# A decoder trunk on one Trainium2 core: some expert rows added by TensorE through a diagonal of weights, and weight low parts made by VectorE alone

## The chip, the cores and the metric

One core of one Trainium2 chip runs the whole program. The metric is the device time of one execution in microseconds (us). The times of the kernel before are 3512.95, 3510.34 and 3512.21 us, median 3512.21 us.

## The reference, cut to what matters

256 tokens of width 2048 pass through two layers. Each layer is an attention mixer (sliding-window attention in layer 0, differential attention in layer 1), a residual with a layer norm, a PEER expert retrieval, and again a residual with a layer norm. All is float32.

```python
def peer_ffn(x, w_q, subkeys, u, v):        # per chunk of 128 tokens
    q = (xc @ w_q).reshape(T, P_HEADS, 2, P_HALF)
    sc = jnp.einsum('thcd,hckd->thck', q, subkeys)
    s_top, i_top = lax.top_k(sc, P_TOPK)     # 16 of 128 keys on either side
    ...                                      # 16 x 16 candidates, best 16 per head
    g = jax.nn.softmax(best, axis=-1).reshape(T, P_HEADS * P_TOPK)
    e = experts.reshape(T, P_HEADS * P_TOPK) # 8 heads x 16 = 128 experts per token
    ue = u[e]; ve = v[e]
    act = gelu(jnp.einsum('ted,td->te', ue, xc))
    return jnp.einsum('te,ted->td', g * act, ve)

x = layer_norm(ALPHA * x + mix, ...)
x = layer_norm(ALPHA * x + peer_ffn(x, ...), ...)
```

There are 128 x 128 = 16384 experts per layer. The last einsum is a sum over 128 gathered rows of v per token, each with its own weight.

## The kernel before, in words

Tokens lie in the partitions, as T = 2 tiles (t = 0, 1) of 128. The program is written by hand as five engine programs that meet at semaphores; each engine works in the order of its own program.

**Projections in attention and for the first query group.** Weights come in half chunks of 128 x 1024 float32 (512 KB) by SP's queue into four slots `raw`. Each half chunk that is "split" (all of qkv and wo, and the first of the four groups of the query projection) is turned into a high part `w_hi` by ScalarE (L548, 128x1024) and a low part `w_lo = raw - w_hi`. The low part is shared: GpSimd makes its first 512 columns (`low_part`, L448, `POOL_KK = 1`) and VectorE the other 512 (`low_part`, L1073). TensorE then multiplies three products (L814, L815, L816) out of high and low parts. It waits for `hi_done`, `lo_pool` and `lo_dve`; SP waits for the same three before it loads the slot anew. Two low parts are made per chunk, one ahead of `norm`, `move` and `bias` on VectorE and one behind them.

**The softmax steps.** Attention has 16 steps per layer, spread over the chunks of the projections. VectorE's `norm` (L1153 and L1154 in layer 0, L1158 and L1159 in layer 1, then L1156, L1161, L1164) scales the exponentials of the step before, `bias` (L1131, L1136 and small ones) prepares the next, and ScalarE's `exps` (L619) takes the exponential.

**The experts.** After routing, GpSimd gathers rows of u by indirect DMAs (L468), and VectorE multiplies each with x (L1281). Then the sum over rows of v is done in two ways at once. The first 1024 columns (VG) of each v row are gathered (L486, 128 x 1024 per gather, one row per token) and VectorE adds each gathered row with its weight into PSUM (`add_rows`, L1325), 128 gathers for each of the two tiles. The other 1024 columns go through all experts densely: `all_experts` (L995) multiplies v blocks, loaded by SP (L403), with the tokens' weights spread over all experts. Those spread weights are made per tile in 16 batches of 8 tokens: one-hot matrices (ScalarE L674, L678; VectorE L1311 with the weights), eight small matmuls by TensorE (L980), and two copies by ScalarE (L695).

**The stretch of the change.** For tile 1 the spreading (`spread_weights`, `move_spread`) runs beside VectorE's first 64 rows of tile 0: VectorE's program is, for b in 0..15, `weighted_hots(l, b)` (8 instructions) and then `add_rows` of 4 rows. In this stretch the gathers use eight slots, four of `vring` and four of `vblk` (`VWIDE` = 8, for the first `NWIDE` = 56 rows of tile 0), later four. The dense part starts when the last batch is spread. GpSimd's gather waits until the row eight before it has been added (`vslot_clear`, `vslot_free`); SP starts to load v blocks into `vblk` when the 56 rows are added (L400). `onehot` has two buffers: the one-hots of batch b wait for the matmuls of batch b - 2 (`spread_done`), and the matmuls of batch b wait for the copies of batch b - 1 (`spread_moved`).

Of the kernel before, what the change touches and what calls it, by code (L numbers as in the profile page):

```python
# [15 lines left out]
P = 128  # L16
# [11 lines left out]
def decoder_trunk(nc, x, a_w_qkv, a_sinks, a_w_o, b_w_qkv, b_lambda_q1, b_lambda_k1, b_lambda_q2, b_lambda_k2,  # L28
# [22 lines left out]
    POOL_KK = 1  # L51
# [36 lines left out]
    VWIDE, NWIDE = 2 * VRING, 56  # L88
    assert NWIDE % VWIDE == 0
# [63 lines left out]
    with ExitStack() as ctx:  # L153
# [99 lines left out]
        lo_pool = sem("lo_pool")  # L253
        lo_dve = sem("lo_dve")
# [44 lines left out]
        vslot_free = sem("vslot_free")  # L299
        vblk_in = [sem(f"vblk_in{r}") for r in range(VRING)]  # L300
# [67 lines left out]
        def _(sp):  # L368
# [3 lines left out]
            for l in range(DEPTH):  # L372
                for i, (name, col, q, _g) in enumerate(STREAM[l]):
                    src = W[name, l].rearrange("(q k p) n -> q p k n", p=P, k=KK)[q]
                    for half in range(2):
                        h = 2 * (C0[l] + i) + half
                        if h >= SLOTS:

                            if is_split(h - SLOTS):
                                sp.wait_ge(hi_done, splits(h - SLOTS + 1))  # L380
                                sp.wait_ge(lo_pool, splits(h - SLOTS + 1))
                                sp.wait_ge(lo_dve, splits(h - SLOTS + 1))
# [15 lines left out]
                sp.wait_ge(vslot_free, l * JOBS + NWIDE + VWIDE)  # L398
# [16 lines left out]
        def _(pool):  # L415
# [57 lines left out]
            def gather_v(l, t, n, it=0):  # L473
# [4 lines left out]
                for r in range(RING):  # L478
# [5 lines left out]
                    pool.wait_ge(vslot_free, it * (2 * RING) + vslot_clear(l, j))  # L484
# [7 lines left out]
            for l in range(DEPTH):  # L492
# [8 lines left out]
                for i in range(1 if l else 0, WQ_SLOT[l] + CH):  # L501
                    low_part(l, i, 0)
                    low_part(l, i, 1)
                    if i == WQ_SLOT[l]:
                        for t in range(T):
                            norm_share(2 * T * l + t, t, gb1)
# [20 lines left out]
                if l + 1 < DEPTH:  # L527

                    low_part(l + 1, 0, 0)
                    low_part(l + 1, 0, 1)  # L530

        @block.scalar
        def _(a):
# [126 lines left out]
            def move_spread(l, t):  # L660
# [37 lines left out]

                weigh_hot(0, 0, 0)
# [82 lines left out]
        def _(pe):  # L782
# [180 lines left out]
            def spread_weights(l, t):  # L963
# [7 lines left out]
                with pe.Fori(0, TB // 2) as it:  # L971
                    for buf in range(2):
                        for half in range(2):
                            if half == 0:
                                pe.wait_ge(hot2_ready, it * 2 + g0 + buf + 1)
# [468 lines left out]
```

## Time and profile before

| what | value |
|---|---|
| median of 3 runs | 3512.21 us |
| the profiled execution | 3501.12 us |
| its span, first to last instruction | 3499.3 us |
| busy: PE, DVE, POOL, ACT | 63%, 75%, 54%, 25% |
| mean granted TensorE clock | 0.795 |
| HBM read over the span | 312 GB/s |

In the profile PE is TensorE's matmuls and PEld its weight loads, DVE is VectorE, ACT is ScalarE, POOL is GpSimd and SP is the queue of plain DMAs. A granted clock of 1.00 is 2.4 GHz and 0.50 is 1.2 GHz. In the span the stages are: attention and query projection of layer 0 to about 370 us, its dot products with u to 1076 us, the stretch of the change to 1194 us, the dense part to 1655 us, and then the same again for layer 1 to the end. A float32 matmul on plain float32 operands has two records in the trace.

### The profile page before, as it was taken

The numbers are of one execution on the slowest core, as the hardware profiler recorded it, in microseconds if no ns is written. First come the engines' busy times: TensorE is split into PE (matmuls) and PEld (weight loads), VectorE is DVE, ScalarE is ACT, GpSimd is POOL, SyncE is SP. The second block draws the span as 40 slices with busy tenths as digits, with TensorE's granted clock in tenths as the row PEclk, the third lists the DMA queues.
The fourth block names the chain that finished last, engine by engine and source line by source line (L and its number), as shares of the span: only waits on it lengthen the run. The fifth ranks groups of instructions, "written<-read, shape, count | busy, mean of one in ns | idle before, by whom it ended". The sixth has DMA issues, their size and how long they took to land.

```text
span 3499.3 us, 38344 instructions
## 1 busy us (share of the span) xinstructions
PE 2221.7 (63%) x11644; PEld 1973.9 (56%) x11644; DVE 2620.9 (75%) x3726; ACT 890.2 (25%) x1977; POOL 1892.5 (54%) x1334
## 2 busy tenths in 40 slices
PE   7888990013203699997899998970013104799995
PEld 7767880013103688886888877860013104788884
DVE  3754899999999755556466655899999999655556
ACT  3543000039504300000445532000059306200000
POOL 4335676666786443343644444676666785344443
PEclk9999995555555799998899999995555555799997
DMA  6344998999999899998544453998999998999996
GB/s 213 109 127 126 359 407 342 386 384 386 398 422 326 315 373 361 370 385 324 179 151 151 134 162 117 405 403 358 381 382 387 399 421 298 327 376 374 374 382 243
DMA packets 260471, 1094.89 MB, mean 313 GB/s; under 512 B 25728, under 2 KB 26368, under 8 KB 193280
## 3 DMA queue, kind: packets, MB, share of 16 engines
q0 software_dynamic: 147456, 805.37, 58.8%
q1 hardware_dynamic: 110880, 283.15, 23.6%
q10 hardware_dynamic: 2016, 4.93, 0.4%
q8 instruction: 56, 0.92, 0.1%
q14 instruction: 63, 0.52, 0.0%
HBM read 1090.73 MB, written 2.10 MB: 312 GB/s over the span
## 4 chain that ended last, share of the span: by engine, by line
DVE 45%; DMA 23%; PE 16%; issue 8%; POOL 5%; ACT 2%; POOLq 0%; DVEq 0%; SPq 0%; ACTq 0%
DVE ring L1281 24%; DMA vring<-in_peer_v_dram,idxs 19%; DVE ps L1325 7%; PE ps L814 5%; PE ps L815 5%; PE ps L816 5%; DMA ring<-in_peer_u_dram,idx 4%; POOL ring L468 3%; DVE onehot L1311 2%; ACT prob L619 1%; DVE topi L1216 1%; DVE pos L1216 1%; POOL vring L486 1%; ACT w_hi L548 1%; DVE top L1213 1%
## 5 line engine op out<-in xcount | busy, mean ns | idle before, releaser
L468 POOL DMA_INDIRECT ring<-in_peer_u_dram,idx x512 | 984.8, 1923 | 464.5 <-issue 210.6
L1281 DVE CUSTOM_DVE_ANT_0 ring<-ring,xt 128x2048 f32<-128x2048 f32 x512 | 1144.8, 2287 | 48.5 <-DMA ring<-in_peer_u_dram,idx 46.8
L1325 DVE SCALAR_TENSOR_TENSOR ps<-vring,act,ps 128x1024 f32<-128x1024 f32 x456 | 587.6, 1289 | 412.7 <-DMA vring<-in_peer_v_dram,idxs 402.7
L995 PE MATMUL ps<-spread,vblk 128*128 (+1 forms) x4096 | 888.5, 380 | 1.4 <-ACT spread L695 1.4
L995 PEld LDWEIGHTS ps<-spread,vblk 128*128 128x128 f32 x4096 | 780.9, 191 | 108.8 <-ACT spread L695 1.9
L486 POOL DMA_INDIRECT vring<-in_peer_v_dram,idxs x456 | 438.1, 961 | 611.8 <-DVE ps L1325 520.0
L448 POOL TENSOR_TENSOR w_lo<-raw,w_hi 128x512 fp32r<-128x512 f32 x216 | 353.9, 1643 | 423.1 <-ACT w_hi L548 403.3
L968 PE MATMUL ps<-ident,pickf 128*128 128x128 f32 x8 | 2.8, 449 | 773.5 <-DVE act L1299 773.5
L980 PE MATMUL ps<-onehot 128*128 128x128 f32 x1024 | 237.3, 425 | 330.0 <-ACT spread L695 201.1
L968 PEld LDWEIGHTS ps<-ident,pickf 128*128 128x128 f32 x8 | 1.2, 204 | 774.3 <-DVE act L1299 774.3
L980 PEld LDWEIGHTS ps<-onehot 128*128 128x128 f32 x1024 | 220.3, 327 | 347.6 <-ACT onehot L688 227.3
L1073 DVE TENSOR_TENSOR w_lo<-raw,w_hi 128x512 fp32r<-128x512 f32 x216 | 166.7, 778 | 307.6 <-ACT w_hi L548 307.1
L548 ACT CAST w_hi<-raw 128x1024 fp32r<-128x1024 f32 x216 | 224.9, 1046 | 246.4 <-PE ps L816 225.8
L814 PE MATMUL ps<-xT_hi,w_hi 128*128 128x256 f32 x928 | 270.6, 292 | 16.2 <-DVE w_lo L1073 13.2
L815 PE MATMUL ps<-xT_lo,w_hi 128*128 128x256 f32 x928 | 265.2, 286 | 0.0
L816 PE MATMUL ps<-xT_hi,w_lo 128*128 128x256 f32 x928 | 265.0, 286 | 0.0
L674 ACT ACTIVATE onehot<-iota_keys,pickT 128x128 f32<-128x128 f32 x768 | 231.3, 392 | 0.1
L771 ACT COPY vout<-ps 128x512 f32<-128x512 f32 x8 | 4.1, 600 | 888.7 <-PE ps L995 888.7
L835 PE MATMUL ps<-xT_hi,raw 128*128 128x256 f32 x768 | 228.4, 379 | 0.0
L835 PE MATMUL ps<-xT_lo,raw 128*128 128x256 f32 x768 | 228.4, 379 | 0.0
L814 PEld LDWEIGHTS ps<-xT_hi,w_hi 128*128 128x128 f32 x928 | 180.6, 195 | 23.1 <-issue 17.8
L815 PEld LDWEIGHTS ps<-xT_lo,w_hi 128*128 128x128 f32 x928 | 181.0, 195 | 0.1
(159 smaller groups left out, 2859.7 us busy)
## 6 DMA issues: line engine op xcount, KB each, us to landing
vblk<-in_peer_v_dram SPq DMA_DIRECT2D x256, 512.0 KB, 6.6
raw<-in_b_w_qkv_dram SPq DMA_DIRECT2D x96, 512.0 KB, 3.7
raw<-in_peer_w_q_dram SPq DMA_DIRECT2D x64, 512.0 KB, 10.1
raw<-in_a_w_qkv_dram SPq DMA_DIRECT2D x40, 512.0 KB, 3.8
raw<-in_a_w_o_dram SPq DMA_DIRECT2D x32, 512.0 KB, 3.8
raw<-in_b_w_o_dram SPq DMA_DIRECT2D x32, 512.0 KB, 4.1
ring<-in_peer_u_dram,idx POOLq DMA_INDIRECT x512, 10.0
vring<-in_peer_v_dram,idxs POOLq DMA_INDIRECT x456, 6.9
```

Source lines behind the costliest of these rows:

```text
L448: pool.tensor_tensor(w_lo[:, r, 0:share, :], raw[:, r, 0:share, :], w_hi[:, r, 0:share, :].bitcast(F32), ALU.subtract).then_inc(lo_pool, 1)
L468: pool.indirect_dma_start(out=ring[:, r, :], out_offset=None, in_=peer_u.rearrange("l e d -> (l e) d"), in_offset=bass.IndirectOffsetOnAxi ...
L486: pool.indirect_dma_start(out=vslot(j), out_offset=None, in_=peer_v.rearrange("l e (h d) -> (l e h) d", d=VG), in_offset=bass.IndirectOffs ...
L548: a.copy(w_hi[:, h % SLOTS], raw[:, h % SLOTS]).then_inc(hi_done, 1)
L814: pe.matmul(out_ap, s_hi, m_hi, start=start, stop=False, skip_group_check=True)
L815: pe.matmul(out_ap, s_hi, m_lo, start=False, stop=False, skip_group_check=True)
L816: return pe.matmul(out_ap, s_lo, m_hi, start=False, stop=stop, skip_group_check=True)
L835: last = pe.matmul(ps[:, lo + b // 2, (b % 2) * 256:(b % 2) * 256 + 256], raw[:, r, kk, b * P:(b + 1) * P], x_[:, k, :].bitcast(F32), star ...
L980: last = pe.matmul(ps[:, 4 + half, q * P:(q + 1) * P], onehot[:, buf, 0, 4 * half + q, :], onehot[:, buf, 1, 4 * half + q, :], start=True, ...
L995: last = pe.matmul(ps[:, c // 2, (c % 2) * T * P:(c % 2 + 1) * T * P], vblk[:, r, c * P:(c + 1) * P], spread[:, :, at_, :], start=first an ...
L1281: v.tensor_tensor_reduce(ring[:, r, :], ring[:, r, :], xt[:, t, :], 1.0, 0.0, ALU.mult, ALU.add, act[:, t, col:col + 1]).then_inc(slot_fre ...
L1325: v.scalar_tensor_tensor(out=acc, in0=vslot(j), scalar=act[:, t, bass.ds(it * stride + col + r, 1)], in1=acc, op0=ALU.mult, op1=ALU.add).t ...
```

## The change

`POOL_KK`, GpSimd's `low_part` and the two semaphores `lo_pool` and `lo_dve` go; VectorE makes the whole low part of 128x1024 in one instruction and counts `lo_done`. GpSimd's program keeps its shares of the layer norms and the gathers.

Of the first 56 rows of tile 0, each fourth one (columns 3, 7, ... 55, `PE_ROWS` = 14 rows) is no longer added by VectorE. For batch b < 14 of tile 1's spreading, ScalarE makes a 128x128 diagonal of the row's weights (`make_diag`: the identity times the weight of each token) in one of four buffers that lie in the tile `cand`, and TensorE, behind the eight matmuls of its batch, multiplies that diagonal with the gathered row in two matmuls of 512 columns, accumulated over the 14 rows in PSUM banks 0 and 1. VectorE adds that sum once, with `ALPHA` times x, behind the four rows of batch 14; so `add_half` for that half of tile 0 uses 1.0 in place of `ALPHA`. The dense part, which needs the same banks, waits for that addition (`pe_rows_merged`). The waits for slots are counted apart for VectorE (`vslot_free`) and TensorE (`pe_slot_free`). For tile 1 the loops over batches of ScalarE and TensorE are written out; for tile 0 they stay loops.

```diff
-            def low_part(l, i, half):                       # GpSimd
-                ...
-                pool.tensor_tensor(w_lo[:, r, 0:share, :], raw[:, r, 0:share, :],
-                                   w_hi[:, r, 0:share, :].bitcast(F32), ALU.subtract).then_inc(lo_pool, 1)
...
-                v.tensor_tensor(w_lo[:, r, POOL_KK:HK, :], raw[:, r, POOL_KK:HK, :],
-                                w_hi[:, r, POOL_KK:HK, :].bitcast(F32), ALU.subtract).then_inc(lo_dve, 1)
+                v.tensor_tensor(w_lo[:, r], raw[:, r], w_hi[:, r].bitcast(F32), ALU.subtract).then_inc(lo_done, 1)
...
+        def on_pe(j):
+            return j < NWIDE and j % VRING == VRING - 1
+        def vslot_clear(l, j):
+            earlier = j - (VWIDE if j < NWIDE + VRING else VRING)
+            if earlier >= 0 and on_pe(earlier):
+                return pe_slot_free, pe_rows(l, earlier) + 1
+            return vslot_free, dve_rows(l, max(earlier + 1, 0))
...
-                sp.wait_ge(vslot_free, l * JOBS + NWIDE + VWIDE)
+                sp.wait_ge(vslot_free, dve_rows(l, NWIDE))
+                sp.wait_ge(pe_slot_free, pe_rows(l, NWIDE))
...
+                def make_diag(b):                           # ScalarE
+                    if b < PE_ROWS:
+                        col = VRING * b + VRING - 1
+                        if b >= 4:
+                            a.wait_ge(pe_slot_free, l * PE_ROWS + b - 3)
+                        a.mul(diag(b), ident[:], act[:, 0, col:col + 1]).then_inc(diag_ready, 1)
+                if t:
+                    for b in range(TB):
+                        weigh_hot(b % 2, b, 0)
+                        make_diag(b)
+                        if b:
+                            move_batch(b - 1, 0)
...
+                for b in range(TB):                         # TensorE, tile 1
+                    batch(b % 2, b // 2)
+                    if b < PE_ROWS:
+                        row = VRING * b + VRING - 1
+                        pe.wait_ge(diag_ready, l * PE_ROWS + b + 1)
+                        pe.wait_ge(*vslot_in(l, row))
+                        for h in range(VG // GROUP):
+                            last = pe.matmul(ps[:, h, :], diag(b), vslot(row)[:, h * GROUP:(h + 1) * GROUP],
+                                             start=b == 0, stop=b == PE_ROWS - 1)
+                        last.then_inc(pe_slot_free, 1)
...
+                pe.wait_ge(pe_rows_merged, l + 1)           # ahead of all_experts
...
                     add_rows(l, 0, b * VRING, VRING)        # VectorE; skips rows that are on_pe
+                    if b == PE_ROWS:
+                        v.wait_ge(pe_slot_free, pe_rows(l, NWIDE))
+                        xs = xt[:, 0, 0:VG]
+                        v.scalar_tensor_tensor(out=xs, in0=xs, scalar=ALPHA,
+                                               in1=ps[:, 0:2, :].rearrange("p b n -> p (b n)"), op0=ALU.mult,
+                                               op1=ALU.add).then_inc(pe_rows_merged, 1)
```

## Rows read from the trace of the kernel before

**Rows 1.** Windows: length; PE, PEld, DVE, ACT, POOL busy (instructions); PEclk; DMA share; GB/s.
```profile
85.00:237.00 152.00, 128.19 (x889) 106.08 (x890) 104.83 (x271) 77.02 (x208) 46.12 (x31) 0.97 0.35 107
1094.03:1181.39 87.36, 44.11 (x192) 40.87 (x192) 86.09 (x146) 55.90 (x133) 43.94 (x52) 0.64 0.85 284
...
1130.43:1137.71 7.28, 3.78 (x16) 3.48 (x16) 7.17 (x14) 4.66 (x12) 3.75 (x5) 0.50 0.87 290
...
1203.00:1638.00 435.00, 435.00 (x2017) 382.95 (x2016) 239.96 (x188) 0.00 (x0) 175.55 (x205) 1.00 0.98 370
1755.00:2060.00 305.00, 276.89 (x1834) 249.36 (x1834) 197.95 (x352) 147.42 (x272) 128.59 (x82) 0.95 0.45 140
2880.00:3000.00 120.00, 52.15 (x227) 48.00 (x227) 116.58 (x190) 69.98 (x167) 66.38 (x69) 0.60 0.88 304
```

**Rows 2.** Chain that ended last, by line, in 1090 to 1185 us.
```profile
by line: DVE ps L1325 53.9%; DVE onehot L1311 28.7%; issue 18.8%; DVEq L1324 0.3%; POOLq L485 0.0%
```

**Rows 3.** Timeline of one batch: start us, us, engine, line, operation, shapes, count [idle before].
```profile
1130.39 2.20 DVE L1311 TENSOR_SCALAR onehot<-iota_keys,pickT 128x128 f32<-128x128 f32 x8
1131.29 0.94 POOL L486 DMA_INDIRECT vring<-in_peer_v_dram,idxs  x1 [0.39 <-issue]
1131.60 3.48 PEld L980 LDWEIGHTS ps<-onehot 128*128 128x128 f32 x16 [3.79 <-DVE onehot L1311]
1131.61 3.78 PE L980 MATMUL ps<-onehot 128*128 128x128 f32 x16 [3.50 <-DVE onehot L1311]
1132.52 5.25 DVE L1325 SCALAR_TENSOR_TENSOR ps<-vblk,act,ps 128x1024 f32<-128x1024 f32 x4
1133.80 0.59 ACT L695 COPY spread<-ps 128x512 f32 x1 [1.47 <-PE ps L980]
1134.60 0.94 POOL L486 DMA_INDIRECT vblk<-in_peer_v_dram,idxs  x1 [2.37 <-DVE ps L1325]
1135.51 0.59 ACT L695 COPY spread<-ps 128x512 f32 x1 [1.12 <-PE ps L980]
1135.92 0.94 POOL L486 DMA_INDIRECT vblk<-in_peer_v_dram,idxs  x1 [0.39 <-issue]
1137.67 2.20 DVE L1311 TENSOR_SCALAR onehot<-iota_keys,pickT 128x128 f32<-128x128 f32 x8
1138.46 1.15 ACT L678 ACTIVATE onehot<-onehot,one 128x1024 f32<-128x1024 f32 x1
1143.27 2.44 ACT L674 ACTIVATE onehot<-iota_keys,pickT 128x128 f32<-128x128 f32 x8
```

**Rows 4.** The end of the dense part in layer 0, timeline.
```profile
1638.68 2.05 ACT L771 COPY vout<-ps 128x512 f32<-128x512 f32 x4 [444.50 <-PE ps L995]
1651.98 2.72 DVE L1325 SCALAR_TENSOR_TENSOR ps<-vring,act,ps 128x1024 f32<-128x1024 f32 x2 [0.66 <-DMA vring<-in_peer_v_dram,idxs]
1654.74 1.22 DVE L1334 SCALAR_TENSOR_TENSOR xt<-xt,ps 128x1024 f32<-128x1024 f32 x1
```

**Rows 5.** DVE's groups by form, 85 to 237 us: xcount, busy us, mean ns.
```profile
L1073 DVE TENSOR_TENSOR w_lo<-raw,w_hi 128x512 fp32r<-128x512 f32 x31 | 21.4, 692 | 38.5 <-ACT w_hi L548 38.5
L1153 DVE TENSOR_TENSOR rd<-rs,sk 128x4 f32<-128x4 f32 x15 | 18.6, 1241 | 0.0
L1156 DVE TENSOR_SCALAR prob<-prob,rd 128x256 f32<-128x256 f32 x32 | 14.7, 519 | 0.3
L1136 DVE TENSOR_REDUCE mx<-prob 128x4 f32<-128x1024 f32 x8 | 9.8, 1220 | 0.3
L1139 DVE TENSOR_TENSOR mx<-mx,sink 128x4 f32<-128x4 f32 x15 | 2.5, 165 | 0.5
```

**Rows 6.** Chain that ended last, by line, in 85 to 237 us.
```profile
by line: ACT prob L619 14.4%; issue 10.4%; DVE rd L1153 10.0%; ACT w_hi L548 9.3%; DVE prob L1131 8.2%; DVE prob L1156 7.7%; DVE mx L1136 7.3%; DVE w_lo L1073 5.9%; PE ps L814 3.5%; PE ps L815 3.0%; PE ps L816 2.9%; DVE oT_lo L1174 2.6%; AC
```

**Rows 7.** Timeline of a step in layer 1.
```profile
1804.64 0.69 DVE L1073 TENSOR_TENSOR w_lo<-raw,w_hi 128x512 fp32r<-128x512 f32 x1 [2.49 <-ACT w_hi L548]
1804.68 4.26 POOL L448 TENSOR_TENSOR w_lo<-raw,w_hi 128x512 fp32r<-128x512 f32 x3 [6.46 <-PE ps L816]
1805.45 1.03 DVE L1159 TENSOR_SCALAR rd<-rd,sm 128x2 f32<-128x2 f32 x1
1806.52 2.58 DVE L1161 TENSOR_SCALAR prob<-prob,rd 128x256 f32<-128x256 f32 x2
1840.94 0.21 DVE L1144 TENSOR_SCALAR nm<-mx 128x4 f32<-128x4 f32 x1
```

**Rows 8.** Chain that ended last, by line, in 1755 to 2060 us.
```profile
by line: PE ps L814 19.9%; PE ps L815 19.1%; PE ps L816 19.0%; ACT prob L619 5.5%; DVE prob L1161 4.0%; PE ps L892 3.5%; PE ps L935 3.3%; ACT w_hi L548 3.1%; DVE rd L1159 3.1%; issue 2.9%; DVE prob L1131 2.9%; PE ps L909 2.7%; DVE mx L1136 
```

**Rows 9.** Timeline in layer 0: three multiplications of `norm` with no wait.
```profile
114.26 0.87 DVE prob L1156 x3
```

**Rows 10.** DMA issues, 1090 to 1180 us: count, median us to landing.
```profile
vblk<-in_peer_v_dram,idxs POOLq DMA_INDIRECT x24, 5.4
vring<-in_peer_v_dram,idxs POOLq DMA_INDIRECT x24, 5.5
```

**Rows 11.** Waits in 1690 to 2120 us: who waited for whom, total us, times, longest.
```profile
ACT w_hi L548 <- DMA raw<-in_b_w_qkv_dram: 2.3, 1, 2.3
```

More of the change, by code:

```diff
@@ L88, in decoder_trunk @@
     VWIDE, NWIDE = 2 * VRING, 56
+    PE_ROWS = NWIDE // VRING
     assert NWIDE % VWIDE == 0
@@ L499, in early @@
                         gather_u(l, row)
[L501 to L506, printed above, removed]
+                for t in range(T):
+                    norm_share(2 * T * l + t, t, gb1)
                 pool.wait_ge(routed, ROUTES * l + 1)
@@ L970, in spread_weights, with batch @@
                 g0 = TB * (T * l + t)
[L971 to L975, printed above, removed]
-                            pe.wait_ge(hot1_weighed, it * 4 + 2 * (g0 + buf) + half + 1)
-                            pe.wait_ge(spread_moved, it * 4 + 2 * (g0 + buf) + half + 1)
-                            for q in range(4):
-                                last = pe.matmul(ps[:, 4 + half, q * P:(q + 1) * P],
-                                                 onehot[:, buf, 0, 4 * half + q, :],
-                                                 onehot[:, buf, 1, 4 * half + q, :], start=True, stop=True)
-                            last.then_inc(spread_done, 1)
+                def batch(buf, it):
+                    for half in range(2):
+                        if half == 0:
+                            pe.wait_ge(hot2_ready, it * 2 + g0 + buf + 1)
+                        pe.wait_ge(hot1_weighed, it * 4 + 2 * (g0 + buf) + half + 1)
+                        pe.wait_ge(spread_moved, it * 4 + 2 * (g0 + buf) + half + 1)
+                        for q in range(4):
+                            last = pe.matmul(ps[:, 4 + half, q * P:(q + 1) * P],
+                                             onehot[:, buf, 0, 4 * half + q, :],
+                                             onehot[:, buf, 1, 4 * half + q, :], start=True, stop=True)
+                        last.then_inc(spread_done, 1)
@@ new lines, in spread_weights @@
+                if t == 0:
+                    with pe.Fori(0, TB // 2) as it:
+                        for buf in range(2):
+                            batch(buf, it)
+                    return
+                for b in range(TB):
[8 more added lines that the diff above has]
+                        last.then_inc(pe_slot_free, 1)
@@ L1331, in add_half @@
                 if half == 0:
-                    v.wait_ge(vslot_free, l * JOBS + (t + 1) * PICKS + VWIDE)
-                ins = v.scalar_tensor_tensor(out=xs, in0=xs, scalar=ALPHA, in1=vsum(t), op0=ALU.mult, op1=ALU.add)
+                    v.wait_ge(vslot_free, dve_rows(l, (t + 1) * PICKS))
+                    v.wait_ge(pe_rows_merged, l + 1)
+                ins = v.scalar_tensor_tensor(out=xs, in0=xs, scalar=ALPHA if half or t else 1.0, in1=vsum(t), op0=ALU.mult, op1=ALU.add)
                 if half == 0:
```

41 lines of the change are left out of this document (20 added, 21 removed).

## The prediction

> **What bounds the kernel now.** I read the windows by stage first [rows 1]. In 1094 to 1181 us, twelve batches of the stretch in which tile 1 is spread, VectorE is busy 86.1 of 87.4 us, PE 44.1, ACT 55.9, POOL 43.9, at a DMA share of 0.85 and a granted clock of 0.64; layer 1 has the same stretch. The reader is to see one full engine. The chain of this stretch holds VectorE's row additions (54%), its one-hots (29%) and issue time, and nothing else [rows 2]. In the dense part PE is busy 435 of 435 us at clock 1.00 [rows 1]: whatever starts it earlier starts all of it earlier. Its end is not PE's: PE's last block is done at 1638.7, the last rows are added at 1654.7 behind gathers [rows 4]; both have a fixed amount of work from the start of the dense part on. In the attention stretches PE is busy 128 of 152 us (layer 0, its 16 softmax steps) and 277 of 305 (layer 1) [rows 1]. In layer 0 the chain runs through ScalarE's exponentials and VectorE's small operations, PE holds only some 10% of it [rows 6]; in layer 1 PE has near 70% and softmax steps cut in [rows 8].
>
> **Rows given to TensorE.** A batch now takes 7.28 us on VectorE, from hots at 1130.39 to hots at 1137.67 [rows 3]: 2.13 us until the additions start and 5.15 for four of them, 1.287 each. Without one addition 5.99 is left. Fourteen batches: 14 x 1.287 = 18.0 us per layer. Added on VectorE: one merge of 128x1024 with PSUM, like L1334's 1.22 us [rows 4], ahead of the one-hots of batch 15 and so on the path to the dense part. It waits for the diagonal product of batch 13, a batch earlier, so I give that wait nothing; if PE lags by more than a batch it costs what PE lags. Net 16.8 us per layer, if nothing else needs more than 5.99 us per batch.
>
> ScalarE has 2.44 + 1.15 + two copies of 0.59 = 4.77 us [rows 3]. The diagonal is one more operation of 128x128, of which eight take 2.44, so 0.31: 5.08, and its waits of 1.47 and 1.12 us for PE [rows 3] are slack, since they end with PE's matmuls. POOL: four gathers of 0.94 with 0.39 between are 5.3 us, with its small addition for every second batch (no row of its own in this count; the gap before a first gather, 2.37 [rows 3], holds it) at most 5.6. Its idle time of 2.4 us is nearly used up, but it stays below 5.99. Gathers land in 5.4 to 5.5 us [rows 10], and a row has two batches, 12 us, from its issue to its use: slack of 6 us, or 2 if POOL is late by 4. Bytes: four gathers of 512 KB in 5.99 us are 350 GB/s, where the dense part moves 370 [rows 1]. If DMA stopped at 340 GB/s the batch would be 6.2 us, 5 us more in both layers; I keep that for the range.
>
> TensorE is the near one. Its eight matmuls are 16 records, 3.78 us at half clock [rows 3]. The trace shows no 128x512 float32 matmul. The nearest are the dense ones, 128x256: 2017 records in 435 us at full clock [rows 1], 0.216 us each. Two matmuls of 512 columns are four records of twice that, estimate 1.73 us at full clock, 3.45 at half. From below, four records of the present length would be 0.86; from above, 3.45 with the half-clock one-hots gives 7.23 us per batch. At full clock both together are about 1.9 + 1.7 = 3.6. So the batch is 5.99 at 2.4 GHz and up to 7.23 at 1.2 GHz, and at 7.23 nothing is gained. I take the value near 6: with PE busy 3.78 of 7.28 us the clock is already granted at 0.64, between the levels, and where PE is busy nearly all the time the rows show 0.95 to 1.00 [rows 1]. A PE that falls behind is busy all the time, and then it should catch up; VectorE waits only for the matmuls of two batches before. I charge 0.1 us per batch for lags: 16.8 - 1.4 = 15.4 us per layer, 30.8 in all.
>
> The Trainium skill ("TensorE: Matmul & The Clock Gate", section "What's actually happening") says that the throttled clock is the default and that activity releases it. By that rule the diagonals bring the release themselves and the sum stands; by the stretch's own clock of 0.64 as a constant a batch would be (3.6 x 1.0) / 0.64 = 5.6 us of PE work, also under 5.99; only a clock that stays at 0.50 undoes it.
>
> SP's wait at L400 now names PE's rows too; PE's 14th row is done a few us later against the batch than VectorE's addition was, while two batches (14.6 us) and the merge still lie before the first block is needed, and loads land sooner than that. Writing out the loops costs ScalarE and PE nothing that I can see. In the dense part and behind it all moves with its start. Queued behind PE's new waits (the diagonal, the row's landing) are the matmuls of the next batch and through them ScalarE's copies; this is the slower case below.
>
> **Low parts by VectorE alone.** Each low part on VectorE grows from 128x512, 0.69 us, to 128x1024, which I take at 1.22 like the reduction of as many elements [rows 5]: + 0.53. There are 216; where VectorE waits for the high part (38.5 us idle in 152 [rows 5]) this is hidden. On the chain in layer 0 the low part has 5.9% of 152 us = 9.0 us, 13 of them: + 6.9 us. In layer 1 I take one per softmax step that is on the chain, nine: + 4.8. The first low part of each layer's stream stands alone ahead of PE, 0.53 each, about 1 more: + 12.7 us in all.
>
> Against that, VectorE stalls behind GpSimd's low part. L1153 works on four elements per partition and takes 1.24 us, L1139 on as many 0.165 [rows 5]; L1159 on two takes 1.03, L1144 0.21 [rows 7]; both stand right behind a GpSimd low part. The multiplication L1161 starts at 1806.52 and lasts 2.58 for two, while GpSimd's third low part ends at 1804.68 + 4.26 = 1808.94 [rows 7]; three unstalled ones of half that size take 0.87 [rows 9]. Gone in layer 0: L1153 is 10.0% of 152 us [rows 6], 15.2, or 12 of 1.24, each shorter by 1.07: 12.9. L1156 averages 519 ns against an unstalled 290 [rows 5, 9]: 32 x 0.23 = 7.3, three quarters on the chain: 5.5. In layer 1: L1159 is 3.1% of 305 us [rows 8], 9.5, nine times: 9 x 0.85 = 7.6. L1161 is 4.0%, 12.2 us [rows 8], against 9 x 0.6: 6.8. Sum 32.8, net 20. PE cuts part of it off where it is next late (in layer 0 it has 24 us of idle time for 11.5 of gain): I take four fifths, 16 us. From both sides: nothing relieved, + 12.7; all relieved, - 20 and perhaps a few more where the low part comes earlier. The raw slots come free 1.2 us after the high part in place of up to 1.8; loads were waited for only 2.3 us in 430 [rows 11], so that brings nothing, and slower release behind `bias` is hidden by the same slack.
>
> The row alone shows a stall beside GpSimd's instruction, not its cause. The Trainium skill ("SBUF — State Buffer", section "SBUF: two separate sides") calls the port pair that VectorE and GpSimd share "an exclusive lock, not a bandwidth split". By it all of the 32.8 us goes with the GpSimd instructions; if the small operations were slow for a reason of their own, such as waiting for ScalarE's sums, the low parts would cost their + 12.7.
>
> **Sum.** The profiled execution took 3501.12 us: 3501.1 - 30.8 - 16 = 3454. The median of the runs is 11.1 us above that execution; from it, 3512.2 - 46.8 = 3465.4, so I say 3466.
>
> **The rivals.** (A) TensorE paces the stretch at 1.2 GHz: 7.23 us per batch, gain 14 x 0.05 - 1.22, nothing; the time is 3512 + 1 - 16 = 3497. For it: a clock of 0.50 over the batch shown [rows 1]. Against: the grant rises where PE is busy. (B) No relief in attention: the low parts cost 12.7 and the stretch gains 31: 3494. For it: VectorE is on the chain in layer 0. Against: rows 7, a stall that ends where GpSimd ends. (C) Slower: PE's in-order waits make a loop. PE stands at a diagonal or a row that has not landed, the next batch's matmuls stand behind it, ScalarE's copies behind these, and a handoff of 1.12 us [rows 3] comes on top of PE's half-clock work: 7.23 + 1.12 = 8.35 us per batch. That is 14 x 1.07 + 1.22 = 16.2 us more per layer, 32.4 in all, and with - 16 from attention 3529. It ends above the kernel before from a batch of 7.76 us on: (16 / 2 - 1.22) / 14 = 0.48 over 7.28. Against it: diagonals are made ahead by four buffers, and rows land with slack [rows 10].
>
> **How the numbers follow.** Forecast 63%, its own range 3455 to 3482; A 12%, B 13%, C 7%; the last 5% go to more than the forecast's gain in attention. The predicted time is 3466. The range 3450 to 3498 takes in A and B at their values and leaves out C and part of the rest. A measurement here tells some 0.2%, 7 us, from no change: faster 0.90, same 0.03 (between B and C), slower 0.07.
>
> **What would show it.** Right: hots of L1311 repeat every 6.0 to 6.2 us in the stretch, VectorE still full, granted clock above 0.64, the dense part starts some 15 us earlier against the stretch's start and has its length unchanged; L1153 and L1159 near 0.2 us, L1073 at 1.22; layer 0's attention shorter by 8 or more, layer 1's by 6 or more. Wrong: VectorE idle for PE at L1311 (A, C), PE waiting for rows of `vring` or `vblk` (C), or L1153 still above 1 us (B).

## The result and the profile after

The changed kernel takes 3427.18 us (median of 4 runs, 3420.43 to 3431.71) against 3511.28 for the kernel before (4 runs, 3508.41 to 3512.95): a ratio of 0.976, 95% interval 0.9742 to 0.9777. The forecast was 3466, its range 3450 to 3498. The direction was right; the gain of 84 us is 1.8 times the 47 of the sum, and the time lies below the range.

Lengths of the stages come from the profiled executions, cut at the first layer-norm statistics of each norm, at the clearing of VectorE's sum in PSUM, and at the first dense matmul. These are the marks of the kernel after (line, engine, operation, count: shortest, median, longest ns, first and last start in us, forms):

```profile
L1120 DVE BATCH_NORM_AGGREGATE mv<-stats x8: 253/258/264, 288.8 to 3404.1; 128x2 f32<-128x24 f32 x8
L1333 DVE MEMSET ps<- x2: 912/912/912, 1064.8 to 2840.4; 128x1024 f32 x2
L1027 PE MATMUL ps<-spread,vblk x4096: 379/379/792, 1163.3 to 3382.7; 128*128 x189, 128*128 128x256 f32 x7
```

So attention of layer 0 ends at 288.8, the spreading stretch starts at 1064.8 and the dense part at 1163.3 us. For all kernels of this study, in us, with the layers marked 0 and 1 (the routing and the dot products are left out: 773.6 to 777.4 in every one):

| kernel | attention 0 | spreading 0 | dense 0 | attention 1 | spreading 1 | dense 1 | span | median of runs |
|---|---|---|---|---|---|---|---|---|
| before | 303.6 | 116.1 | 468.3 | 459.8 | 116.1 | 464.1 | 3499.3 | 3511.3 |
| after | 288.8 | 98.5 | 465.6 | 434.9 | 98.7 | 464.6 | 3424.8 | 3427.2 |
| e1_rows_only | 303.2 | 98.6 | 468.0 | 462.3 | 98.4 | 471.1 | 3473.9 | 3470.3 |
| e2_low_only | 289.9 | 115.7 | 464.5 | 436.6 | 116.2 | 466.4 | 3462.4 | 3467.3 |
| e3_beside | 310.6 | 98.8 | 464.8 | 465.5 | 98.7 | 471.2 | 3483.2 | 3476.2 |
| e4_norm_first | 282.2 | 98.6 | 469.5 | 429.0 | 98.6 | 464.9 | 3415.9 | 3413.7 |
| e5_filler | 305.3 | 116.0 | 471.8 | 453.8 | 116.2 | 462.3 | 3496.2 | 3501.9 |
| e6_half_low | 284.5 | 98.7 | 470.4 | 428.8 | 98.4 | 463.2 | 3418.9 | 3422.1 |
| e7_lows_last | 280.4 | 98.9 | 462.7 | 424.9 | 98.6 | 466.8 | 3404.0 | 3405.2 |
| e8_more_rows | 288.5 | 95.8 | 472.6 | 437.8 | 94.4 | 466.4 | 3426.5 | 3426.5 |
| e9_alone_subnorm | 304.1 | 116.2 | 473.2 | 449.8 | 116.2 | 466.7 | 3498.0 | 3499.7 |
| e10_alone_norm3 | 304.6 | 115.9 | 471.0 | 453.6 | 116.2 | 468.2 | 3500.7 | 3500.3 |
| e11_last_and_more | 277.6 | 97.4 | 476.2 | 425.9 | 94.1 | 479.6 | 3425.3 | 3407.8 |

The span fell by 74.5 us: 35.0 in the two spreading stretches (17.6 and 17.4), 39.7 in the attentions (14.8 and 24.9), and on balance nothing elsewhere. Kernels whose attention has the same program differ by 1 to 3 us there (303.6, 303.2 and 305.3; 434.9, 436.6 and 437.8), and dense parts with the same program by up to 11 (462.3 to 473.2), e11 left out. Each stage length comes from one execution. A difference in attention or spreading is read more finely from its stage than from the whole, but one of 1 to 3 us says little.

Windows of the kernel after, columns as in [rows 1]: attention of layer 0, the stretch of the change, one batch of it, the dense part, and projections with softmax steps in layer 1.

```profile
81.00:225.00 144.00, 133.52 (x935) 110.50 (x936) 102.72 (x279) 79.09 (x211) 0.00 (x0) 0.98 0.39 118
1088.00:1160.00 72.00, 48.94 (x225) 33.42 (x226) 70.91 (x133) 54.42 (x133) 43.60 (x51) 0.91 0.96 357
1101.62:1107.51 5.89, 3.85 (x20) 2.54 (x20) 5.82 (x13) 4.95 (x13) 4.05 (x6) 1.00 1.02 408
1161.00:1623.00 462.00, 447.68 (x2067) 393.22 (x2067) 257.83 (x202) 4.42 (x7) 184.93 (x215) 0.98 0.97 365
1700.00:1950.00 250.00, 246.43 (x1740) 225.66 (x1739) 166.77 (x294) 133.35 (x234) 0.00 (x0) 1.00 0.53 162
```

Against [rows 1] the reader is to see a batch of 5.89 us where it was 7.28, with VectorE still full (70.91 of 72.00) and a granted clock of 0.91 over the stretch where it was 0.64; and in attention an empty POOL column and a PE with 10.5 us left idle of 144 where it was 24 of 152.

The batch in the timeline of the kernel after, to be laid beside [rows 3], and the merge:

```profile
1101.62 2.13 DVE L1342 TENSOR_SCALAR onehot<-iota_keys,pickT 128x128 f32<-128x128 f32 x8
1102.83 2.14 PE L995 MATMUL ps<-onehot 128*128 128x128 f32 x16 [1.62 <-issue]
1103.12 0.39 ACT L706 ACTIVATE cand<-ident,act 128x128 f32<-128x128 f32 x1
1103.67 3.93 DVE L1358 SCALAR_TENSOR_TENSOR ps<-vring,act,ps 128x1024 f32<-128x1024 f32 x3
1104.80 1.88 PE L1012 MATMUL ps<-vring,cand 128*128 128x512 f32 x4
1107.51 2.20 DVE L1342 TENSOR_SCALAR onehot<-iota_keys,pickT 128x128 f32<-128x128 f32 x8
...
1156.43 1.21 DVE L1444 SCALAR_TENSOR_TENSOR xt<-xt,ps 128x1024 f32<-128x1024 f32 x1
```

The one-hot matmuls take 2.14 us where they took 3.78 at half clock, the row's product 1.88 in four records (estimate 1.73), the merge 1.21 (1.22). The hots of the first fourteen batches follow one another by 5.89 to 5.96 us in layer 0. In the waits of 1080 to 1160 us PE stood for a row 2.4 us in all (waiting engine and line, releaser: total us, times, longest):

```profile
PE ps L1012 <- DMA vblk<-in_peer_v_dram,idxs: 1.4, 2, 1.2
PE ps L1012 <- DMA vring<-in_peer_v_dram,idxs: 1.0, 1, 1.0
```

VectorE's groups by form in layer 1, 1650 to 2065 us, kernel after (count | busy us, mean ns | idle before):

```profile
L1105 DVE TENSOR_TENSOR w_lo<-raw,w_hi 128x1024 fp32r<-128x1024 f32 x129 | 157.0, 1224 | 133.7 <-ACT w_hi L549 133.6
L1230 DVE TENSOR_TENSOR orow<-orow,subg 128x512 f32<-128x512 f32 x8 | 5.5, 692 | 0.3
L1192 DVE TENSOR_SCALAR prob<-prob,rd 128x256 f32<-128x256 f32 x16 | 4.9, 350 | 0.3
L1195 DVE SCALAR_TENSOR_TENSOR prob<-prob,rd 128x128 f32<-128x128 f32 x16 | 4.9, 348 | 0.3
L1190 DVE TENSOR_SCALAR rd<-rd,sm 128x2 f32<-128x2 f32 x16 | 3.7, 229 | 0.6
```

The same groups in the kernel before, 1690 to 2120 us:

```profile
L1073 DVE TENSOR_TENSOR w_lo<-raw,w_hi 128x512 fp32r<-128x512 f32 x126 | 100.9, 807 | 168.6 <-ACT w_hi L548 168.3 <-issue 0.2
L1159 DVE TENSOR_SCALAR rd<-rd,sm 128x2 f32<-128x2 f32 x16 | 16.7, 1047 | 0.6
L1199 DVE TENSOR_TENSOR orow<-orow,subg 128x512 f32<-128x512 f32 x8 | 12.4, 1549 | 0.3
L1161 DVE TENSOR_SCALAR prob<-prob,rd 128x256 f32<-128x256 f32 x16 | 10.8, 717 | 0.3
L1164 DVE SCALAR_TENSOR_TENSOR prob<-prob,rd 128x128 f32<-128x128 f32 x16 | 8.9, 599 | 0.3
```

The whole low part takes 1224 ns, as charged. The two-element operation fell from 1047 to 229 ns, the multiplication from 717 to 350, the last line of `norm` (L1164, 128x128) from 599 to 348, and L1199 from 1549 to 692. The last two, and VectorE's own 128x512 low parts (mean 807 ns where an unstalled one takes 0.69 us [rows 5, 7]), stand in no term of the sum.

### The profile page after: what moved, and what is told of

It is laid out like the page before. It is cut to its first block, busy times and chain, and to the rows that moved or that the text cites. A ratio compares the mean times of both kernels' runs of the same rounds, so it can differ in the third digit from the quotient of the medians.

```text
span 3424.8 us, 37525 instructions
## 1 busy us (share of the span) xinstructions
PE 2226.6 (65%) x11756; PEld 1950.0 (57%) x11756; DVE 2625.1 (77%) x3700; ACT 896.0 (26%) x2005; POOL 1521.2 (44%) x1118
## 4 chain that ended last, share of the span: by engine, by line
DVE 44%; DMA 25%; PE 14%; issue 8%; POOL 5%; ACT 2%; POOLq 0%; DVEq 0%; SPq 0%; ACTq 0%
DVE ring L1312 25%; DMA vring<-in_peer_v_dram,idxs 19%; DVE ps L1358 5%; DMA ring<-in_peer_u_dram,idx 5%; PE ps L829 5%; PE ps L830 4%; PE ps L831 4%; POOL ring L476 3%; DVE onehot L1342 1%; ACT prob L620 1%; DVE w_lo L1105 1%; DVE topi L1247 1%; DMA vblk<-in_peer_v_dram,idxs 1%; DVE pos L1247 1%; POOL vring L495 1%
## 5 line engine op out<-in xcount | busy, mean ns | idle before, releaser
L476 POOL DMA_INDIRECT ring<-in_peer_u_dram,idx x512 | 966.6, 1888 | 525.7 <-DVE act L1312 230.5
L1358 DVE SCALAR_TENSOR_TENSOR ps<-vring,act,ps 128x1024 f32<-128x1024 f32 x442 | 569.7, 1289 | 410.2 <-DMA vring<-in_peer_v_dram,idxs 401.6
L1105 DVE TENSOR_TENSOR w_lo<-raw,w_hi 128x1024 fp32r<-128x1024 f32 x216 | 262.9, 1224 | 241.3 <-ACT w_hi L549 241.1
L995 PE MATMUL ps<-onehot 128*128 128x128 f32 x1024 | 201.6, 376 | 275.4 <-ACT spread L696 200.8
L995 PEld LDWEIGHTS ps<-onehot 128*128 128x128 f32 x1024 | 186.3, 279 | 307.9 <-ACT onehot L689 227.1
L464 POOL TENSOR_TENSOR xt<-xt,gb 128x704 f32<-128x704 f32 x8 | 21.2, 2650 | 743.7 <-ACT xt L569 743.7
L549 ACT CAST w_hi<-raw 128x1024 fp32r<-128x1024 f32 x216 | 225.1, 1047 | 242.6 <-PE ps L831 230.3
## 6 DMA issues: line engine op xcount, KB each, us to landing
raw<-in_peer_w_q_dram SPq DMA_DIRECT2D x64, 512.0 KB, 10.2
```

Of the source, the lines that this page charges most:

```text
L476: pool.indirect_dma_start(out=ring[:, r, :], out_offset=None, in_=peer_u.rearrange("l e d -> (l e) d"), in_offset=bass.IndirectOffsetOnAxi ...
L995: last = pe.matmul(ps[:, 4 + half, q * P:(q + 1) * P], onehot[:, buf, 0, 4 * half + q, :], onehot[:, buf, 1, 4 * half + q, :], start=True, ...
L1105: v.tensor_tensor(w_lo[:, r], raw[:, r], w_hi[:, r].bitcast(F32), ALU.subtract).then_inc(lo_done, 1)
L1358: v.scalar_tensor_tensor(out=acc, in0=vslot(j), scalar=act[:, t, bass.ds(it * stride + col + r, 1)], in1=acc, op0=ALU.mult, op1=ALU.add).t ...
```

## The experiments

Times are medians; a ratio is to the kernel before measured beside that kernel, with its 95% interval. The medians of the kernel before in the four groups of measurements were 3511.28 (the result), 3508.01 (e1 to e4), 3508.62 (e5 to e8) and 3512.42 us (e9 to e11), so kernels of different groups are better compared by their ratios or stages.

**e1 and e2: the halves of the change, each alone.** The first is the kernel before with everything of the rows (`on_pe`, `make_diag`, `pe_slot_free`, the merge) and nothing of the low parts, the second the kernel before with everything of the low parts:

```diff
-            pool.tensor_tensor(w_lo[:, r, 0:share, :], ...).then_inc(lo_pool, 1)
-                v.tensor_tensor(w_lo[:, r, POOL_KK:HK, :], ...).then_inc(lo_dve, 1)
+                v.tensor_tensor(w_lo[:, r], raw[:, r], w_hi[:, r].bitcast(F32), ALU.subtract).then_inc(lo_done, 1)
```

> The kernel before with TensorE's rows alone; the low parts stay shared between GpSimd and VectorE. Theory 1 (the two halves of the change are independent, and the surplus over the prediction lies in attention): the stretch of tile 1's spreading shortens by 17.5 us per layer, attention stays, so about 35 us less than before, 3476. Theory 2 (part of the surplus is an interaction, such as a TensorE clock that is carried from one stage into the next): clearly less than 35 us, 3490 or more.

> The kernel before with the low parts made by VectorE alone; no rows on TensorE. Theory 1: attention of layer 0 shorter by some 15 us and of layer 1 by some 25, so about 40 to 48 us less than before, 3463 to 3471, TensorE's granted clock in layer 1's attention at 1.00 but for one dip. Theory 2 (interaction with the rows): 20 us less, as the prediction had it with 16, or less.

e1 took 3470.32 us, 0.9881 (0.9855 to 0.9906), e2 3467.26, 0.9892 (0.9865 to 0.992). By the medians that is 37.7 and 40.8 us, together 78.5 of the 84, and the product of the two ratios, 0.9774, lies within the interval of the whole change. No interaction shows, and the stages say the same (e1 has the spreading of the kernel after and the attention of the one before, e2 the reverse).

**e3: GpSimd's instruction put back, without its work.** The kernel after, where GpSimd subtracts an unused tile of 128x512 from itself beside each low part:

```diff
+            def beside_low(h_rel, l):          # GpSimd, for each half chunk
+                pool.wait_ge(hi_done, splits(h + 1))
+                ...
+                pool.tensor_tensor(cand[:].rearrange("p m k -> p (m k)"), both, both, ALU.subtract).then_inc(beside, 1)
```

> The changed kernel, and GpSimd beside each high part makes a 128x512 subtraction of a constant tile that nobody uses (results stay as they are; it is extra work). Theory 1 (VectorE stalls behind GpSimd's instruction at their shared port, and the gain is the end of these stalls): L1184 and L1190 go back from 0.16 and 0.23 us to about 1.2 and 1.0, TensorE's gaps and the clock of 0.5 behind them come back, and with the longer low part the attention is slower than in the kernel before: 3427 + 40 + 13 = 3480. Theory 2 (the gain is the earlier low part and the waits on GpSimd's count that are gone): the time stays within 5 us of 3427.

It took 3476.17 us, 0.9901 (0.9878 to 0.9924). No product waits for what the instruction makes, and all of the gain in attention is gone: it takes 310.6 and 465.5 us, 7.0 and 5.7 more than in the kernel before. The longer low parts remain, which accounts for the sign; their price by e6 is 4.3 and 6.1 us. Groups by form of e3, 85 to 245 us in layer 0 and then 1755 to 2080 in layer 1:

```profile
L1201 DVE TENSOR_TENSOR rd<-rs,sk 128x4 f32<-128x4 f32 x15 | 15.0, 1000 | 0.0
L469 POOL TENSOR_TENSOR cand<-mask 128x512 f32<-128x512 f32 x32 | 50.1, 1566 | 110.3 <-ACT w_hi L566 93.7 <-PE ps L848 11.8 <-issue 4.3
...
L1122 DVE TENSOR_TENSOR w_lo<-raw,w_hi 128x1024 fp32r<-128x1024 f32 x88 | 118.9, 1360 | 69.2 <-ACT w_hi L566 69.2
L1207 DVE TENSOR_SCALAR rd<-rd,sm 128x2 f32<-128x2 f32 x15 | 12.0, 801 | 0.5
```

The four-element operation is back at 1000 ns and the one on two elements at 801. The stall comes from GpSimd's instruction itself. The reading by which those operations are slow for a reason of their own falls, and so does the one by which the gain came from the waits on GpSimd's count that are gone. The Trainium skill ("SBUF — State Buffer", section "SBUF: two separate sides") says that of a GpSimd instruction that reads SBUF and a VectorE instruction with two SBUF inputs, the one that starts first gets the shared port pair for the whole instruction, and the other blocks. The row of L1201, which reads `rs` and `sk`, agrees.

**e6: what the longer low part costs.** The kernel after with VectorE making only the second half of each low part, 128x512. Nobody makes the first half: TensorE takes the high part in its place, so this kernel leaves the low part of those 512 columns out of its result, with as many matmuls as before:

```diff
-                        return tuple(w[:, r, kk, c0:c0 + n] for w in (w_hi, w_lo))
+                        return tuple(w[:, r, kk, c0:c0 + n] for w in (w_hi, w_lo if kk else w_hi))
...
-                v.tensor_tensor(w_lo[:, r], raw[:, r], w_hi[:, r].bitcast(F32), ALU.subtract).then_inc(lo_done, 1)
+                v.tensor_tensor(w_lo[:, r, 1:HK, :], raw[:, r, 1:HK, :],
+                                w_hi[:, r, 1:HK, :].bitcast(F32), ALU.subtract).then_inc(lo_done, 1)
```

> The changed kernel with VectorE's low part of 128x512 again (0.69 in place of 1.22 us) and no one making the other half: the products of the first 512 columns use the high part in place of the low part, so this part of the computation is changed. Theory 1 (the longer low part costs what stands on the chain, 28 to 34 us of it in 1.22 us pieces, times 0.53/1.22): attention shorter by 12 to 15 us in both layers together, 3413. Theory 2 (with the stalls gone it is hidden by TensorE): 0 to 4 us.

It took 3422.05 us, 0.9752 (0.9736 to 0.9768). This splits the net of attention. Before to e6 is the relief alone: 303.6 - 284.5 = 19.1 us in layer 0, 459.8 - 428.8 = 31.0 in layer 1. e6 to after is the price of the other 512 columns: 4.3 and 6.1, together 10.4. That is under the 12 to 15 of the first theory and over the 0 to 4 of the second. It rests on one execution of each kernel; the ratios of the whole kernels, 0.9752 and 0.976, do not tell them apart. The relief of layer 0 is near the predicted one (12.9 + 5.5 = 18.4); that of layer 1 is twice the predicted 7.6 + 6.8 = 14.4.

**e9 and e10: where layer 1's relief lies.** The kernel before, where VectorE alone makes the low parts of nine half chunks out of 216, beside the sub-norm's last multiplication L1199 (e9) or beside `norm` of the same head groups (e10); GpSimd writes one column in their place:

```diff
+    ALONE = {2 * C0[1] + 24 * g + n for g in range(3) for n in (38, 39, 40)}   # e10: (41, 42, 43)
...
+                if h in ALONE:
+                    pool.memset(idle1[:, ...], 0.0).then_inc(lo_pool, 1)
+                    return
...
+                k0 = 0 if h in ALONE else POOL_KK
```

> The kernel before; in layer 1, for each of the first three head groups, the three low parts that GpSimd makes beside the sub-norm and ahead of the bias of step 3 (half chunks 38 to 40 of the group) are made whole by VectorE. Theory 1 (what the prediction left out: in a head group the stalls of VectorE's own low parts, 3.48 for 1.38 us, and of L1199, 1.67 for 0.69, stand on the chain that ends in TensorE's gap): - 2.0 us per group and some clock with it, attention of layer 1 shorter by 6 to 9 us, 459.8 to 451 to 454. Theory 2 (only the norm's stalls count, as the prediction had it): 459 to 462.

> The kernel before; in layer 1, for each of the first three head groups, the three low parts beside the norm of step 3 (half chunks 41 to 43 of the group) are made whole by VectorE. Theory 1: L1159 falls by 0.85 and L1161 by 1.9, the low part ahead grows by 0.53, so - 2.2 us per group and some clock, attention of layer 1 shorter by 7 to 10 us, 450 to 453. Theory 2 (TensorE's gap has another cause): 459 to 462.

e9 took 3499.71 us, 0.9961 (0.9945 to 0.9977), e10 3500.28, 0.9971 (0.9957 to 0.9986). In attention of layer 1 they are shorter by 10.0 and 6.2 us, against 6 to 9 and 7 to 10 by the first theory of either, and at most 0.8 by the second. TensorE's waits for `norm` in layer 1's attention, in the kernel before, e9, e10 and the kernel after:

```profile
PE ps L909 <- DVE prob L1164: 16.9, 6, 5.4
PE ps L915 <- DVE prob L1171: 7.6, 6, 2.3
PE ps L915 <- DVE prob L1171: 10.2, 6, 3.2
PE ps L923 <- DVE prob L1195: 3.2, 3, 1.1
```

These waits shrink by 9.3 us in e9 and by 6.7 in e10, so most of both gains is this wait. No wait of TensorE for GpSimd's low part (L448) stands in the list of the kernel before. Here is the place in the timeline of the kernel before:

```profile
1793.54 4.68 POOL L448 TENSOR_TENSOR w_lo<-raw,w_hi 128x512 fp32r<-128x512 f32 x3 [4.83 <-ACT w_hi L548]
1793.70 1.67 DVE L1199 TENSOR_TENSOR orow<-orow,subg 128x512 f32<-128x512 f32 x1
1795.29 3.48 DVE L1073 TENSOR_TENSOR w_lo<-raw,w_hi 128x512 fp32r<-128x512 f32 x2
1810.07 1.11 PE L909 MATMUL ps<-ident,prob 128*128 128x128 f32 x4 [5.42 <-DVE prob L1164]
```

and in e9:

```profile
1799.69 0.69 DVE L1206 TENSOR_TENSOR orow<-orow,subg 128x512 f32<-128x512 f32 x1
1800.30 2.35 DVE L1080 TENSOR_TENSOR w_lo<-raw,w_hi 128x1024 fp32r<-128x1024 f32 x2
```

Multiplication and two low parts take 5.1 us in the kernel before and 2.95 in e9, though the low parts of e9 are twice as large. They stand ahead of `bias` of the next step, and 5.42 us of PE's idle time at the end of that chain (the row of L909) is where it is paid. So half sizes shared between the two engines were no division of the work in this place: they blocked one another. Both kinds of stall, the one that the prediction counted (e10) and the one that it left out (e9), are shown to lie on TensorE's path.

**e5: the clock behind those gaps.** The kernel before, with five matmuls of no use in the three longest of PE's waits for `norm` in layer 1:

```diff
+                if l == 1 and s in (3, 7, 11):
+                    pe.wait_ge(pt_moved, done - 1)
+                    for _ in range(5):
+                        pe.matmul(ps[:, 6, :], ident[:], mask[:].rearrange("p m k -> p (m k)"), start=True, stop=True)
                 pe.wait_ge(prob_ready, l * STEPS + s + 1)
```

> The kernel before, and in layer 1 TensorE multiplies the mask with the identity five times (128x512, nobody uses it) ahead of its wait for the norm of steps 3, 7 and 11, where it stands idle for 5.4 us each time. Theory 1 (the granted clock falls to 0.50 behind these gaps, for 3.4, 6.8 and 6.8 us, and TensorE is the bound then): the clock stays at 1.00 there and attention of layer 1 gets shorter by up to 8.5 us, 459.8 to about 452, though TensorE does more. Theory 2 (the clock behind the gaps costs nothing): 459.8 or longer.

It took 3501.86 us, 0.9984 (0.9973 to 0.9995): more work and slightly less time, by an interval that just leaves out 1. Attention of layer 1 went from 459.8 to 453.8. Windows 1700 to 2000 us, first of the kernel before:

```profile
1700.00:2000.00 300.00, 283.13 (x1993) 260.86 (x1993) 169.43 (x295) 146.55 (x249) 141.20 (x88) 0.97 0.52 161
```

and of e5:

```profile
1700.00:2000.00 300.00, 295.97 (x2066) 267.17 (x2066) 170.56 (x297) 148.31 (x250) 144.21 (x90) 1.00 0.53 163
```

The granted clock rises from 0.97 to 1.00. In the kernel before, each of the three gaps is followed by 3.4 to 6.8 us of projection matmuls at the level of 1.2 GHz, and these go. In the kernel after the gaps go of themselves, and its clock is 1.00 in 1700 to 1950 us; one dip is left later in the stage.

How much of the relief is clock can be read from TensorE's busy time in the whole attention of layer 1, here of the kernel before, e6, the kernel after and e5:

```profile
1662.50:2122.30 459.80, 418.21 (x2656) 375.54 (x2656) 262.48 (x441) 213.46 (x346) 224.13 (x134) 0.95 0.50 157
1631.00:2059.80 428.80, 407.97 (x2656) 368.33 (x2656) 214.22 (x442) 213.52 (x346) 11.00 (x4) 0.97 0.54 169
1628.90:2063.80 434.90, 408.99 (x2656) 368.28 (x2656) 283.15 (x443) 213.40 (x346) 11.01 (x4) 0.97 0.53 167
1666.70:2120.50 453.80, 422.24 (x2686) 373.43 (x2686) 261.73 (x442) 213.07 (x346) 223.79 (x134) 0.97 0.51 159
```

The same 2656 records take 418.2 us before and 408.0 in e6, and the idle time falls from 41.6 to 20.8 us. So the relief of 31.0 is 20.8 us of waiting and 10.2 us of matmuls that ran faster. In layer 0 the same reading gives 17.7 and 1.4 of 19.1, so the clock has little part there. In e5 the idle time falls by 10.0 and the busy time grows by 4.0. Its 15 extra matmuls take an estimated 14 us (two records each, of 0.47 us as in the row's product), so the others got faster by about 10 us there too. Their net is the 6.0. e5 and e9 act on the same gaps, so their gains are not to be added.

**e4 and e7: the low parts behind the softmax chain.** The kernel after, with one low part of each chunk behind `norm` (e4), and with both behind `bias` (e7):

```diff
-                    low_part(l, 2 * i + 3)
                     s3, s1, s0 = step_at(l, i - 3), step_at(l, i - 1), step_at(l, i)
                     if s1 is not None:
                         norm(l, s1)                 # e4: low_part(l, 2 * i + 3) here
...
                     if s0 is not None:
                         bias(l, s0)
+                    low_part(l, 2 * i + 3)          # e7
                     low_part(l, 2 * i + 4)
```

> The changed kernel with VectorE's norm of a softmax step ahead of the first low part of the chunk. Theory 1 (in the softmax steps the low part of 1.22 us stands on the chain ahead of norm, 11.9% of 144 us in layer 0 and 5.7% of 290 us in layer 1, together 33 us): taken off where TensorE is not busy (10.5 us idle in layer 0, some 18 in layer 1), so 8 to 25 us less than the changed kernel, 3402 to 3419. Theory 2 (TensorE then waits for the low parts that come later): no change or slower than 3427.

> The changed kernel with both low parts of a chunk behind norm, move, sub-norm and bias. Theory 1 (everything that is taken off the softmax chain counts until TensorE is full): at least as short as with norm first, attention 282 and 429 us or a few us less, 3405 to 3414. Theory 2 (low parts come too late for TensorE or for the raw slots): longer than with norm first, TensorE waits for L1105's line.

e4 took 3413.68 us, 0.9725 (0.9704 to 0.9746), e7 3405.18, 0.9707 (0.969 to 0.9723), the best of the study and some 0.5% under the kernel after by the ratios. In the kernel after the low part had become 11.9% of the chain in layer 0 (it was 5.9% [rows 6]); e7 takes 8.4 and 10.0 us out of the attentions. Its windows in layers 0 and 1:

```profile
81.00:217.00 136.00, 133.00 (x934) 110.76 (x935) 102.85 (x273) 79.08 (x211) 0.00 (x0) 0.97 0.40 128
1740.00:2010.00 270.00, 266.16 (x1728) 237.49 (x1728) 193.43 (x334) 147.24 (x255) 0.00 (x0) 1.00 0.53 168
```

PE is busy 133.0 of 136 and 266.2 of 270 us. What bounds attention now is TensorE, and an edit of VectorE's order has 3 to 4 us left in each of these windows.

**e8 and e11: more rows on TensorE.** 21 of the 56 rows in place of 14, in the kernel after (e8) and in e7 (e11):

```diff
-    PE_ROWS = NWIDE // VRING
+    ON_PE = [j for j in range(NWIDE) if j % VRING == VRING - 1 or j % VWIDE == 1]
+    PE_ROWS = len(ON_PE)
```

> The changed kernel with three of eight rows on TensorE, 21 per layer in place of 14. VectorE alone would take 5.3 us per batch. Theory 1 (VectorE was the only bound, and GpSimd with four gathers of 0.94 + 0.39 us and its addition comes next at about 5.6): spreading stretch 98.6 - 14 x 0.3 = 94 us, 9 us less in all, 3418. Theory 2 (TensorE, with 1.9 to 3.8 us of one-hots and 2.6 to 5.2 us of diagonals per batch, or DMA at 375 GB/s, comes next): 98 us or longer.

> The changed kernel with both low parts behind bias, and three of eight rows on TensorE. Theory 1 (the gains are independent, and the spreading stretch keeps its 2.8 and 4.3 us): 3405 - 7 = 3398. Theory 2 (the DMA has no more to give, and what the stretch gains the dense part gives back): 3405, within its noise.

e8 took 3426.53 us, 0.9763 (0.9744 to 0.9783), which is not told apart from the kernel after; e11 took 3407.77, 0.9702 (0.9683 to 0.9722), not told apart from e7. Seven additions are 7 x 1.29 = 9.0 us of VectorE per layer; the stretch gave 2.7 and 4.3. The stretch of e8:

```profile
1088.00:1150.00 62.00, 52.13 (x246) 33.76 (x245) 58.89 (x118) 55.68 (x139) 41.13 (x49) 0.97 1.00 385
```

and who waited there for rows (1080 to 1155 us):

```profile
PE ps L1016 <- DMA vblk<-in_peer_v_dram,idxs: 7.6, 5, 2.0
DVE ps L1362 <- DMA vring<-in_peer_v_dram,idxs: 6.2, 4, 3.9
```

The DMA share is 1.00 at 385 GB/s. VectorE, busy 58.9 of 62 us, is no longer full: it now waits for rows, and those 6.2 us are near what the stretch of layer 0 fell short of 9.0. That the gathers are slow for want of DMA bandwidth, and not because eight slots or GpSimd's issues hold them back, is not shown. The few us won in the stretch do not reach the total. In e11's profiled execution the dense parts are longer (476.2 and 479.6 where e7 has 462.7 and 466.8), but that execution took 3427.14 us where its other four took 3406.98 to 3408.81. Why the total does not gain stays open.

## Why the prediction was right or wrong, point by point

- **The batch without one addition** was forecast at 5.99 us, charged as 6.09 with lags; it measured 5.89 to 5.96. VectorE stayed the only full engine and PE's lags cost nothing: 35.0 us in two layers where the sum had 30.8.
- **TensorE's clock** was the disputed point of the stretch, and rises as argued: 0.91, in the batch shown 1.00. A (the stretch paced at 1.2 GHz) is out. The Trainium skill ("TensorE: Matmul & The Clock Gate", section "What's actually happening") says that activity releases the clock; the rise from 0.64 to 0.91 agrees.
- **C**, the loop through PE's in-order waits, did not appear: 2.4 us of waits for rows in 80. SP's wait, ScalarE's 5 us of work and POOL's gathers stayed under the batch, as costed.
- **The longer low parts** cost 4.3 + 6.1 = 10.4 us (e6 to after); the sum had 12.7.
- **Relief in layer 0** was 19.1, the sum had 18.4. That it is so near is in part luck. The term for L1156 set 519 ns, the mean of 128x256, against 290, which the prediction itself calls half that size. The kernel after takes 349 for 128x256, so the term is 32 x 0.17 x 3/4 = 4.1 in place of 5.5.
- **Relief in layer 1 is the step that failed.** The mechanism was right and B is out (e3), but the term was mis-sized: 14.4 against 31.0. It counted only the waiting behind L1159 and L1161, the two lines that it took from the chain. Waiting fell by 20.8 us; the term left out that VectorE's own low parts, L1199 and L1164 stalled too (for the first two e9 shows that it reaches TensorE). And it had nothing for the clock, though each gap of PE was followed by matmuls at 1.2 GHz: 10.2 us. A row for the first omission stood in the trace of the kernel before: L1073 at 807 ns in layer 1, where it has 692 in layer 0 [rows 5]. How the 6.4 us of waiting that are missing divide among those lines is open.
- **The discount of one fifth**, for PE being next late, took off 4 us that the runs do not show. PE had idle time left after the change too (10.5 of 144 us), which e7 then used.
- **The shift of 11.1 us** to the median was wrong. It took the distance between the profiled execution and the median as a property of the kernel. In the later measurements runs of the kernel before lie between 3499 and 3523 us, so its profiled 3501.1 was at their low end, while the profiled 3426.6 of the kernel after is its median within 1 us. On the execution's own time the forecast was 3454, 27 us over the measured 3426.6: 17 from the relief (16.6 of it layer 1's), 4 from the discount, 4 from the spreading, 2 from the low parts. The shift adds the rest of the 39.
- **The range** ended at 3450, though 5% was given to more relief than costed. The bound from above, all relieved, went over the counted lines alone. A real one would have been every VectorE instruction that ran beside one of GpSimd, against its mean without, and the matmuls at 1.2 GHz behind each gap.

## What to carry to other kernels

When an engine leaves a shared port, sum the stalls over every instruction of the other engine that overlapped it (its mean beside against its mean alone), its own share of the split work first, and not only over the lines that the chain names. When a chain that feeds TensorE gets shorter, add what the granted clock gives back behind each gap that closes. After work has moved to an engine, look where it stands in that engine's order: here the moved low parts were best behind the softmax chain (e7), and that took another 18.4 us out of the attentions.

## What the runs showed of the hardware that was not expected

- With an unused GpSimd instruction of 128x512 beside each low part (1566 ns on average), VectorE's operation on four elements per partition takes 1000 ns where it takes 156 in the kernel after, and the kernel is 49 us slower though its data is not touched (e3).
- GpSimd is slowed down as well. In the page of the kernel after, GpSimd's issue of an indirect DMA takes 1888 ns in the dot products with u and 961 in the sums over v:

```profile
L476 POOL DMA_INDIRECT ring<-in_peer_u_dram,idx x512 | 966.6, 1888 | 525.7 <-DVE act L1312 230.5
L495 POOL DMA_INDIRECT vring<-in_peer_v_dram,idxs x456 | 438.4, 961 | 595.5 <-DVE ps L1358 507.8
```

  In the timeline the same line L476 needs 0.94 us as soon as VectorE has left its multiplications for the routing:

```profile
528.32 2.28 DVE L1312 CUSTOM_DVE_ANT_0 ring<-ring,xt 128x2048 f32<-128x2048 f32 x1
529.51 1.91 POOL L476 DMA_INDIRECT ring<-in_peer_u_dram,idx  x1 [0.30 <-issue]
530.53 0.87 DVE L1244 MAX8 top<-sc 128x8 f32<-128x128 f32 x4
531.72 0.94 POOL L476 DMA_INDIRECT ring<-in_peer_u_dram,idx  x1 [0.30 <-issue]
```

  That it is the same lock is argued from the first point; no run here changed it.
- Fifteen matmuls of no use made attention of layer 1 6.0 us shorter (e5).
- A product of a 128x128 diagonal with 1024 columns of float32 takes 1.88 us at a granted clock of 1.00, where VectorE's weighted addition of the same row takes 1.29: TensorE is the slower engine for it and worth it only while it idles.
- With gathers of rows of 4 KB the DMA engines were busy at a share of 1.00 and moved 385 GB/s over 62 us (e8). That this is a ceiling is not shown: one batch of the kernel after has 408.
